# Sums of squares of queries and keys in a layer of a transformer kernel: one fp32 product, or two fp32r products of high and low parts

**Profile.** One profiled execution on the slowest core, in us unless ns is written; L12 is line 12 of the kernel. 1 busy time (PEld: TensorE's weight loads), 2 busy tenths in 40 slices (PEclk: granted clock), 3 DMA queues, 4 the chain that ended last, 5 costly groups with the idle time before them and its releaser, 6 DMA issues.

```text
span 3327.9 us, 39178 instructions
## 1 busy us (share of the span) xinstructions
PE 3185.5 (96%) x16114; PEld 2626.5 (79%) x16114; DVE 1682.6 (51%) x2163; ACT 1095.3 (33%) x1437; POOL 1568.8 (47%) x1138
## 2 busy tenths in 40 slices
PE   6999999999999999999999999999999999989998
PEld 5988878787878788789887777766888776768886
DVE  5763565757484443534546566655221378642213
ACT  3221243434343332332222444444222342142222
POOL 3544466556473454444444411136444556344543
PEclk9999999999999999999999999999999999989999
DMA  4544421211121323245444211112233242123331
GB/s 143 177 165 139 139 99 64 76 64 64 64 76 52 99 91 101 89 140 177 152 152 136 64 39 39 51 39 89 90 101 101 76 139 76 64 64 93 97 101 64
DMA packets 279316, 320.04 MB, mean 96 GB/s; under 512 B 6866, under 2 KB 245089, under 8 KB 278946
## 3 DMA queue, kind: packets, MB, share of 16 engines
q1 hardware_dynamic: 240960, 247.48, 23.3%
q10 hardware_dynamic: 38178, 70.06, 6.3%
HBM read 311.22 MB, written 6.29 MB: 95 GB/s over the span
## 4 chain that ended last, share of the span: by engine, by line
PE 85%; DVE 9%; ACT 3%; issue 1%; POOL 1%; DMA 1%; ACTq 0%; SPq 0%; DVEq 0%
PE ps L530 24%; PE ps L531 24%; PE ps L532 24%; PE psx L949 2%; PE psx L721 1%; PE ps L981 1%; PE ps L765 1%; PE psx L699 1%; PE psx L530 1%; PE psx L531 1%; PE psx L532 1%; PE psx L738 1%; POOL Wl L338 1%; PE psx L666 1%; ACT Wh L1197 1%
## 5 line engine op out<-in xcount | busy, mean ns | idle before, releaser
L338 POOL TENSOR_TENSOR Wl<-Wr,Wh 128x512 fp32r<-128x512 f32 x928 | 1280.3, 1411 | 1523.0 <-ACT Wh L1197 1523.0
L530 PE MATMUL ps<-Ah,Wh 128*128 128x512 f32 x2016 | 815.1, 404 | 24.2 <-DVE Al L1778 18.1
L532 PE MATMUL ps<-Ah,Wl 128*128 128x512 f32 x2016 | 789.1, 391 | 0.0
L531 PE MATMUL ps<-Al,Wh 128*128 128x512 f32 x2016 | 789.0, 391 | 0.0
L1197 ACT ACTIVATE Wh<-Wr 128x2048 fp32r<-128x2048 f32 x232 | 442.9, 1909 | 370.4 <-DMA Wr<-in_w_mlp_in_dram 110.5
L530 PEld LDWEIGHTS ps<-Ah,Wh 128*128 128x128 f32 x2016 | 381.3, 189 | 119.1 <-issue 32.4
L531 PEld LDWEIGHTS ps<-Al,Wh 128*128 128x128 f32 x2016 | 381.6, 189 | 87.3 <-issue 10.3
L532 PEld LDWEIGHTS ps<-Ah,Wl 128*128 128x128 f32 x2016 | 380.6, 189 | 81.4
L530 PE MATMUL ps<-Yh,Wh 128*128 128x512 f32 x1088 | 426.3, 392 | 3.8 <-DVE Yl L1829 3.8
L531 PE MATMUL ps<-Yl,Wh 128*128 128x512 f32 x1088 | 424.1, 390 | 0.0
L532 PE MATMUL ps<-Yh,Wl 128*128 128x512 f32 x1088 | 424.1, 390 | 0.0
(11 more groups left out here) (370 smaller groups left out, 3890.8 us busy)
## 6 DMA issues: line engine op xcount, KB each, us to landing
Wr<-in_a_w_in_dram SPq DMA_DIRECT2D x48, 1024.0 KB, 6.7
modw<-in_w_mod_dram ACTq DMA_DIRECT2D x96, 512.0 KB, 5.5
Wr<-in_b_w_in_dram SPq DMA_DIRECT2D x40, 1024.0 KB, 5.0
Wr<-in_w_mlp_in_dram SPq DMA_DIRECT2D x32, 1024.0 KB, 5.7
Wr<-in_w_mlp_out_dram SPq DMA_DIRECT2D x32, 1024.0 KB, 5.2
Wr<-in_a_w_out_dram SPq DMA_DIRECT2D x16, 1024.0 KB, 5.4
Wr<-in_c_w_in_dram SPq DMA_DIRECT2D x16, 1024.0 KB, 5.7
Wr<-in_attn_w_qkv_dram SPq DMA_DIRECT2D x12, 1024.0 KB, 5.1
```

The costliest lines, as they stand in the source:

```text
L338: last = pool.tensor_tensor(E.Wl[:, s, part], E.Wr[:, s, part], E.Wh[:, s, part].bitcast(F32), ALU.subtract)
L530: pe.matmul(o, ah, bh, start=first, stop=False)
L531: pe.matmul(o, ah, bl, start=False, stop=False)
L532: return pe.matmul(o, al, bh, start=False, stop=last)
```

**Old kernel.**

| what | before |
|---|---|
| median of 3 runs (lowest to highest) | 3330.3 us (3326.37 to 3330.44) |
| the profiled execution: time, span | 3329.66 us, 3327.9 us |
| granted clock of TensorE, mean | 0.982 |
| TensorE busy with products | 3185.5 us, 96% |
| VectorE busy | 1682.6 us, 51% |
| GpSimd busy | 1568.8 us, 47% |
| ScalarE busy | 1095.3 us, 33% |
| TensorE's share of the chain that ended last | 85% |

**Reference program.**

```python
def rms_norm(x, g):
    xf = x.astype(jnp.float32)
    y = xf * lax.rsqrt(jnp.mean(xf * xf, axis=-1, keepdims=True) + EPS)
    return (y * g.astype(jnp.float32)).astype(x.dtype)
...
def mixer_b(h, w_in, q_gain, k_gain, w_out):        # the second layer; h is (1, 512, 1024)
    bsz, S, _ = h.shape
    proj = h @ w_in
    n_qkv = 3 * N_B_GROUPS * B_WIDTH
    qkv = proj[..., :n_qkv].reshape(bsz, S, 3, N_B_GROUPS, B_HEADS, HEAD_DIM)   # 3 groups, 8 heads of 128
    z = proj[..., n_qkv:]
    cos, sin = rotary_tables(S)
    outs, lses = [], []
    for g, (window, dilation) in enumerate(B_PATTERNS):
        q = apply_partial_rotary(rms_norm(qkv[:, :, 0, g], q_gain[g]), cos, sin)
        k = apply_partial_rotary(rms_norm(qkv[:, :, 1, g], k_gain[g]), cos, sin)
        o, lse = dilated_window_attention(q, k, qkv[:, :, 2, g], window // dilation, dilation)
        outs.append(o)
        lses.append(lse)
    wgt = jax.nn.softmax(jnp.stack(lses), axis=0)
    o = jnp.einsum('gbsh,gbshd->bshd', wgt, jnp.stack(outs))
    y = o.reshape(bsz, S, B_WIDTH).astype(h.dtype) * jax.nn.silu(z)
    return y @ w_out
```

**Patch.** ScalarE squares each query and key tile twice: into `sq` in fp32, as before, and into `Yh` rounded to fp32r. GpSimd subtracts the second from the first into `Yl`, at the head of each tile's turn in its program. TensorE sums with two fp32r products by `onesB`, a copy of the ones in fp32r that ScalarE makes once, in place of one fp32 product, and waits for GpSimd's subtraction instead of ScalarE's square.

```diff
--- before.py
+++ after.py
@@ -225,10 +225,10 @@
         E.vA, E.wsT, E.bA, E.szA, E.modw, E.macc, E.ssA, E.vst = phase(
             ("vA", [P, TT, AW], F32), ("wsT", [P, 8, P], F32), ("bA", [P, 8, P], F32), ("szA", [P, 2, S], F32),
             ("modw", [P, 2, 2, 512], F32), ("macc", [P, 512], F32), ("ssA", [P, 16], F32), ("vst", [P, 2, S], F32))
-        E.QB, E.KB, E.VB, E.maskB, E.PB, E.ropeB, E.stB = phase(
+        E.QB, E.KB, E.VB, E.maskB, E.PB, E.ropeB, E.stB, E.onesB = phase(
             ("QB", [P, 3, 2, S], F32), ("KB", [P, 3, 2, S], F32), ("VB", [P, 3, TT, 256], F32),
             ("maskB", [P, 27 * P], BF16), ("PB", [P, 2304], F32), ("ropeB", [32, 2, S], F32),
-            ("stB", [P, TT, 4], F32))
+            ("stB", [P, TT, 4], F32), ("onesB", [P, P], F32R))
         E.xcC, E.s0C, E.s1C, E.Ch, E.Cl, E.szC, E.cntC = phase(
             ("xcC", [P, 2, S + 16], F32), ("s0C", [P, S + 16], F32), ("s1C", [P, S + 16], F32),
             ("Ch", [P, 4, S], F32R), ("Cl", [P, 4, S], F32R), ("szC", [P, 4, S], F32), ("cntC", [P, 4, S], F32))
@@ -372,6 +372,8 @@
             for g in range(3):
                 for qk in range(2):
                     for f in range(2):
+                        pool.wait_ge(*A.of("B", "sq", i, t))
+                        pool.tensor_tensor(E.Yl[:, 6 + t % 2, :], E.sq[:, t % 2, :], E.Yh[:, 6 + t % 2, :].bitcast(F32), ALU.subtract).then_inc(*G.did("B", "sql", i, t))
                         if t:
                             rope(i, t - 1)
                         if f == 0:
@@ -717,8 +719,11 @@
         def ssq(i, t):
             r = t % 2
             into(6 + r)
-            pe.wait_ge(*A.of("B", "sq", i, t))
-            pe.matmul(psx[:, 2 + r, :], ones[:], sq[:, r, :], start=True, stop=True).then_inc(*X.did("B", "ssq", i, t))
+            if i + t == 0:
+                pe.wait_ge(*A.of("B", "ones"))
+            pe.wait_ge(*G.of("B", "sql", i, t))
+            pe.matmul(psx[:, 2 + r, :], E.onesB[:], Yh[:, 6 + r, :], start=True, stop=False)
+            pe.matmul(psx[:, 2 + r, :], E.onesB[:], Yl[:, 6 + r, :], start=False, stop=True).then_inc(*X.did("B", "ssq", i, t))
             emptied[6 + r] = A.of("B", "sqrt", i, t)
 
         def scores(i, u):
@@ -1366,6 +1371,8 @@
         act.dma_start(qf[:, 0:HM], I["k_maskB"][:, HM:2 * HM]).then_inc(*LDB.did(1))
         act.dma_start(ropeB[:], I["k_ropeB"]).then_inc(*LDB.did(2))
         norm("B", E.Ah, "A0", summed=None)
+        act.wait_ge(*V.of("ones"))
+        act.activation(E.onesB[:], E.ones[:], ACT.Copy).then_inc(*A.did("B", "ones"))
 
         def sqrt(i, t):
             r = t % 2
@@ -1399,7 +1406,8 @@
                             act.wait_ge(*X.of("B", "ssq", i, t - 2))
                         elif i:
                             act.wait_ge(*V.of("B", "y", 0, 2 * (i - 1) + 1))
-                        act.activation(sq[:, t % 2, :], ps[b][:], ACT.Square).then_inc(*A.did("B", "sq", i, t))
+                        act.activation(sq[:, t % 2, :], ps[b][:], ACT.Square).then_inc(*A.did())
+                        act.activation(Yh[:, 6 + t % 2, :], ps[b][:], ACT.Square).then_inc(*A.did("B", "sq", i, t))
                         if t >= 3:
                             act.wait_ge(*V.of("B", "qk", i, t - 3))
                         elif i:
```

**Predicted.** TensorE sets the pace of the query and key stage, but new waits for in-order GpSimd close a loop that pipelining does not hide. 3330 + 86 - 3 = 3413 us; predicted 3412 us, range 3385 to 3430.

**After the run.** The kernel now needs 2.8% more time.

| what | after |
|---|---|
| median of 4 runs (lowest to highest) | 3424.85 us (3421.58 to 3426.73) |
| ratio to the kernel before, 95% interval | 1.0282 (1.0267 to 1.0296): slower |
| the profiled execution: time, span | 3423.84 us, 3422.1 us |
| granted clock of TensorE, mean | 0.970 |

The kernel became 94.5 us slower (3424.85 against 3330.37 in the same comparison). The page of the kernel after: busy times, and the chain that ended last, by engine and then by line.

The account below looks back on a forecast made before the run.

Parts of the forecast that it names:

- this saves 20 us if TensorE never waits: Second layer's query and key sums: two fp32r products replace one fp32, 0.42 us less, 48 times.
- ScalarE's second square is hidden: Query and key tiles: the high square is one more ScalarE operation of 0.6 us, off the path.
- a loop over the odd root, rotation, split, low part and products: Tiles 1 to 11: 17.0 us per two tiles against 12.7, five turns in four rounds, 86 us more.
- the way from the root to the split's end: Odd tile's root at 617.20 to GpSimd's weight split ending at 632.11: 14.9 us of the loop.
- the subtraction 1.7 where 1.45 was: GpSimd's low part of the next odd tile, put at 1.45 us in the loop.
- the way on to the next root: Two products and the hand-over to the next odd root, put at 0.6 to 0.7 us in the loop.
- the low part of an even tile: In GpSimd's order, said to stand behind the rotation of the odd tile before it and a weight split.
- outside the loops 3 us come back: Eight sums outside the loops each give back 0.42 us, 3 us in all.
- the strongest way to the other side: Low parts ready in time, two tiles of lead absorbing the loop; only TensorE's saving stays, 3310 us; faster given 0.06.

Follow-up runs that it names:

- the products alone: Kernel after, without GpSimd's subtraction; TensorE waits for ScalarE's square and its second product reads the high part again: 3310.93 us, ratio 0.9938.

**Why the prediction was right, and where it was off.**

The main cause: TensorE's sum of squares came to wait for GpSimd, whose program, worked in order, has the rotation of the odd tile and a whole weight split ahead of the low part that TensorE wants. The rotation in turn needs the sum of the tile before it. That closes a loop of 17.0 to 17.5 us for two tiles, which took 12.7 us before, and it turns 20 times. Shown by runs: with the wait kept and the subtraction cut to 8 of 512 columns, so that most of the low part was left out, the kernel took 3400.0 us; with neither wait nor subtraction, and two fp32r products of the high part, 3310.9; with everything in place, 3424.9. So the wait is 89 us, the subtraction's length inside the loop 25, and the shorter products give 19 back, from 3330.

- The prediction said that the time would be 3412 us, between 3385 and 3430, slower. It is 3424.9: inside, 13 us above the point.
- It said that an fp32 sum costs TensorE 0.88 us, two fp32r products 0.46, and that this saves 20 us if TensorE never waits. With the products alone the time fell by 19.1 us, to 3310.9, and sum to sum took 5.93 us in place of 6.34. The Trainium skill, page "FP8 and Floating Point Precision", section "TensorE Precision Notes", has true FP32 as four passes through the array; the trace agrees: 0.88 us is about four times the 0.22 to 0.23 us from product to product.
- It said that ScalarE's second square is hidden. That held as far as the time shows: the kernel with the products alone has the second square as well, and saved 19.1 of the 20 us.
- It said that a loop over the odd root, rotation, split, low part and products takes 17.0 us, and five turns in each of four rounds bring 86 us. The trace after has 17.03 to 17.50 us from odd root to odd root and 89.5 us in all. About 0.4 us in eight of the twenty turns is TensorE's lower clock behind a long wait, which the sum left out: behind a wait of 4.87 us the root came 1.23 us after the first product, behind one of 2.84 us 0.75. The terms were less exact than their sum. In the other twelve turns the way from the root to the split's end took 14.5 us where 14.9 was put, the subtraction 1.7 where 1.45 was, and the way on to the next root 0.9 where 0.6 to 0.7 was. The 14.9 itself was read in the first pair of the second round; in the later pairs of the kernel before the same distance is 15.1 to 16.1 us, and the sum would have come out higher from one of those. Where the prediction named the low part of an even tile as standing behind the rotation and the split, it is the next odd tile's; the chain that it added up is the odd tile's all the same.
- It said that outside the loops 3 us come back. Here it was wrong: what lies outside the loops cost 4.8 us instead, a miss of 8 us and more than half of the distance to the measured time. The terms are 3.7 us more up to the second root of the first round, 1.2 less in the first pairs of the other rounds, 3.3 more between the rounds and 1.0 less behind the last root. In the first round tiles 0 and 1 end together. The sum of tile 0 waits 1.94 us for its second square and its low part, which are formed only then, and that of tile 1 waits 1.57 us for a low part that stands behind the first weight split (455.62 to 460.66 us). And behind a round's last wait the value panels start at the lower clock (0.57 granted in the 3.5 us behind the second round's last root), so that 88.7 us pass to the next round, where the kernel with the products alone takes 87.1.
- It named as the strongest way to the other side that two tiles of lead absorb the loop, at 3310 us. They can't, as the loop comes back to TensorE after two tiles: those take it 11.9 us, and the chain is 17 us long.

The clock in rows: windows of the kernel after, over query and key tiles of the second round, and of the kernel before over the same stage.

```profile
core 0: us, PE busy (x) PEld busy (x) DVE busy (x) ACT busy (x) POOL busy (x), PEclk, DMA share, GB/s
643.00:730.00 87.00, 68.30 (x292) 55.41 (x291) 58.67 (x52) 32.82 (x47) 71.73 (x51) 0.90 0.19 61
```

```profile
617.00:681.00 64.00, 64.00 (x288) 50.33 (x287) 59.05 (x51) 27.63 (x37) 55.35 (x39) 1.00 0.26 83
```

TensorE was busy throughout with 1.00 granted before, and is 18.7 of 87 us idle with 0.90 after. By the timelines the clock follows the waits and isn't the cause: most of the slow products run while TensorE has time to spare before its next wait for GpSimd, and only those of the sum right behind a wait, in the loop, and those behind the last loop lengthen anything. That is an estimated 8 to 10 us of the 94: 0.4 in each of eight turns, 1.7 in each of the three stretches between rounds, and up to 1 behind the last round.

An explanation by GpSimd's amount of work alone is refuted as the main cause, but it is not nothing. With a subtraction of the same size on other rows in its place, and nobody waiting for it, the kernel took 3349.1 us, 38 above the products alone: GpSimd needs 15 us per weight panel, TensorE 11.9, and the low parts of the panels come late, 14 times and by 25.2 us in all. With the split moved behind the odd tile's low part the kernel took 3382.0 us: the same work, 43 us less. What was left there is GpSimd nearly full, 28.3 of 30.2 us busy, and 14.1 us per pair of tiles is more than the 12.7 of the kernel before. By that sum another order alone wouldn't reach the time before, and even with nobody waiting for the subtraction the kernel stayed 19 us above it; other placements weren't tried.

**What to carry to other kernels.**

Before an in-order engine is put between a producer and its consumer, write down what stands ahead of the new entry in its program, and whether any of that waits for the consumer: if so, add up the loop once round and compare it with the pace of the engine that bounds the stage. A share of busy time (GpSimd 47% over the kernel) doesn't tell this; in the stage it was 55 of 64 us, and with a subtraction of next to nothing GpSimd idled 3.9 us at a stretch in four pairs of five while TensorE still waited for it. Here a saving of 0.4 us on the bounding engine could not pay for an operation of 1.4 us on an engine that had 0.9 us to spare per tile (8.7 of 64 us).

**What the runs showed of the hardware.**

Products of 512 columns followed each other by 0.43 us where the granted clock was 0.50 and by 0.227 us where it was 1.00, which are TensorE's two levels, 1.2 and 2.4 GHz. The Trainium skill, page "TensorE: Matmul & The Clock Gate", section "Wait — 56ns, not 53.3ns?", gives 426.7 and 215.7 ns for them; the trace agrees on the first and is 11 ns above the second. In the kernel after, the sum behind the eight longest waits in the loops (4.6 to 4.9 us) ran at the lower level and behind the twelve others (2.7 to 3.3 us) at the higher. With the fp32 product put back, waits of 2.9 to 4.5 us were followed by the lower level, wholly or in part, in 19 of 20 turns, so the length of the wait alone didn't decide it. The fp32 product took 2.04 us there instead of 1.02, and the change's two shorter products were worth 1.0 us per turn in the loop, not 0.42. GpSimd's subtraction of 128 x 512 took between 1.25 and 1.72 us, and one of 128 x 8 took 0.19 to 0.21, and 0.64 in eight of 48.
